# Who splits the weights from the up-projection on: GpSimd's share of the low parts goes to VectorE, VectorE's share of the high parts to ScalarE

### Which function is being tuned?

```python
x = x + g1 * out                                  # out = o @ w_out
h = rmsnorm(x, norm2_g) * (1 + sc2) + sh2
# conv_ffn
u = h @ w_up                                      # 1024 -> 2 x 2816
u = up[:, :-2] * conv_w[0] + up[:, 1:-1] * conv_w[1] + up[:, 2:] * conv_w[2] + conv_b
gate, val = jnp.split(u, 2, axis=-1)
x = x + g2 * ((silu(gate) * val) @ w_down)        # 2816 -> 1024
```

### What was edited?

Two lines, each one condition of who makes a part:

```diff
 def high_on_vector(i):
-    return OUT_AT <= i < SPLIT_LATE or i >= SPLIT_LATE and i % 8 in (2, 6)
+    return OUT_AT <= i < SPLIT_LATE
 
 def low_on_pool(i):
-    return OUT_AT <= i < SPLIT_LATE or i % 2 == 1 and (i >= OUT_AT or i < GATE_N + KT)
+    return OUT_AT <= i < SPLIT_LATE or i % 2 == 1 and i < GATE_N + KT
```

### What did one profiled run look like?

How to read it: one execution, slowest core, us unless ns; L and a number is a source line. 1 busy time by engine, 2 the same in 40 slices (tenths; PEclk the granted TensorE clock), 3 DMA queues, 4 the chain that set the end, 5 groups by cost and what they waited for, 6 DMA issues and landing times. The chain is left out here.

```text
span 562.8 us, 7961 instructions; the slowest of 8 cores (557.4 to 562.8 us)
## 1 busy us (share of the span) xinstructions
PE 485.3 (86%) x2881; PEld 407.6 (72%) x2881; DVE 409.1 (73%) x686; ACT 238.0 (42%) x456; POOL 176.6 (31%) x127
## 2 busy tenths in 40 slices
PE   0869899999999999999987667598988797878897
PEld 0224788888899888878855344597988797778896
DVE  2559796858998556019983444556999999999996
ACT  3644514420067525123243423335574655556620
POOL 0032230000010122033200022633756577577691
PEclk9979799999999999999998887687898999899999
DMA  7897577045669534013012323297366456556631
GB/s 236 297 298 246 164 219 249 0 151 179 209 188 319 190 127 152 22 65 101 3 71 83 114 84 114 84 295 273 113 222 212 166 191 215 194 159 221 223 110 45
DMA packets 26184, 92.90 MB, mean 165 GB/s; under 512 B 2836, under 2 KB 3732, under 8 KB 25632
## 3 DMA queue, kind: packets, MB, share of 16 engines
q1 hardware_dynamic: 25264, 90.41, 47.9%
q10 hardware_dynamic: 720, 1.45, 1.1%
q0 software_dynamic: 160, 0.52, 0.3%
HBM read 90.41 MB, written 1.96 MB: 164 GB/s over the span
## 5 line engine op out<-in xcount | busy, mean ns | idle before, releaser
L242 POOL TENSOR_TENSOR low_slices<-raw_slices,high_slices 128x512 fp32r<-128x512 f32 x31 | 50.7, 1648 | 119.1 <-DVE high_slices L233 74.4
L242 DVE TENSOR_TENSOR low_slices<-raw_slices,high_slices 128x512 fp32r<-128x512 f32 x72 | 53.3, 783 | 8.6 <-ACT high_slices L235 8.1
L242 POOL TENSOR_TENSOR more_low_slices<-raw_slices,more_high_slices 128x512 fp32r<-128x512 f32 x31 | 47.8, 1560 | 30.2 <-ACT more_high_slices L235 30.2
L235 ACT ACTIVATE high_slices<-raw_slices 128x512 fp32r<-128x512 f32 x85 | 49.7, 624 | 10.7 <-DMA raw_slices<-in_stream 5.3
L269 PE MATMUL fi_acc<-fi_h,high_slices 128*128 128x296 f32 x180 | 50.8, 366 | 1.8 <-DVE low_slices L242 1.8
L266 PE MATMUL fi_acc<-fi_h,low_slices 128*128 128x148 f32 x180 | 43.8, 248 | 9.1 <-DVE low_slices L242 9.1
L813 DVE SCALAR_TENSOR_TENSOR pj_mod_acc<-raw_slices,keep_csilu,pj_mod_acc 128x512 f32<-128x512 f32 x56 | 42.1, 751 | 11.3 <-DMA raw_slices<-in_stream 5.5
L269 PE MATMUL fi_acc<-fi_h,more_high_slices 128*128 128x296 f32 x172 | 48.0, 364 | 1.8 <-DVE more_low_slices L242 1.2
L266 PE MATMUL fi_acc<-fi_h,more_low_slices 128*128 128x148 f32 x172 | 41.6, 247 | 4.6 <-DVE more_low_slices L242 4.6
L266 PEld LDWEIGHTS fi_acc<-fi_h,low_slices 128*128 128x128 f32 x180 | 37.3, 209 | 10.2 <-DVE low_slices L242 10.2
L266 PEld LDWEIGHTS fi_acc<-fi_h,more_low_slices 128*128 128x128 f32 x172 | 35.5, 208 | 5.7 <-DVE more_low_slices L242 5.7
(11 more groups left out here) (314 smaller groups left out, 1408.2 us busy)
## 6 DMA issues: line engine op xcount, KB each, us to landing
raw_slices<-in_stream SPq DMA_DIRECT2D x129, 512.0 KB, 5.6
more_raw_slices<-in_stream SPq DMA_DIRECT2D x22, 512.0 KB, 5.0
tokens<-in_xT SPq DMA_DIRECT2D x4, 1024.0 KB, 12.8
mx_bias<-in_bias SPq DMA_DIRECT2D x16, 222.0 KB
fi_x<-in_x_own SPq DMA_DIRECT2D x1, 592.0 KB, 5.8
mx_state<-in_start SPq DMA_DIRECT2D x1, 516.0 KB, 3.9
out_new_state<-mx_state SPq DMA_DIRECT2D x1, 516.0 KB
out_new_v<-values SPq DMA_DIRECT2D x1, 512.0 KB
```

The source lines that it names most:

```text
L235: eng.activation(self.parts(i)[0], raw, ACT.Copy).then_inc(self.hi_act, 1)
L242: eng.tensor_tensor(lo, self.raw_at(PLACE["w", i]), hi.bitcast(F32), ALU.subtract)\
```

### How fast was the old version?

| | |
|---|---|
| median of 3 runs | 565.23 us (564.9 to 565.51) |
| the profiled execution: span of its slowest core (core 6) | 562.8 us |
| what the median lies above that span (the profiled execution has no other time of its own) | 2.4 us |
| spans of the eight cores | 557.4 to 562.8 us |
| busy over the span: TensorE matmuls, VectorE, ScalarE, GpSimd | 485.3, 409.1, 238.0, 176.6 us |
| DMA | 92.90 MB, mean 165 GB/s |

### What was predicted before the run?

VectorE was taken to bound the kernel, partly stalled by GpSimd's subtractions. 7.1 us before block 1, 19.2 in ten blocks and the rest in the final slices make 29.0 less, 533.8; plus 2.4, 536.2; range 530 to 549.

### Faster or slower?

Faster: a run takes 5.1% less time than it did.

The changed kernel takes **536.65 us** (median), 28.7 less than the 565.37 of the kernel before beside it; the ratio is 0.9487, with a 95% interval of 0.9472 to 0.9502. The forecast was 536.2. The median is over four executions; in one of them (573.6 us) the cores of one die ran at a lower clock, and such executions are left out of every ratio and of every median further down.

The account below looks back on a forecast made before the run.

Parts of the forecast that it names:

- What bounds the kernel: Up-projection and final slices: VectorE bounds, but 4.12 us of each 10.84 us block is stall beside GpSimd's subtractions.
- The block: Eight slices of the up-projection: 8.22 us clean VectorE work plus 0.7 stall, 8.92 against 10.84.
- low_g's stall: GpSimd's one remaining subtraction a block holds up VectorE in its run of low parts, by 0.7 us.
- Front: Stage start up to block 1: last columns 1.8 us earlier, block 1 at 410.3 instead of 417.38.
- End: Last 28 slices: TensorE sets the end at 1.00 us a slice, then a tail of 2.8 us.
- term of 1.3 for a stretch at half clock: TensorE, added to the end: one stretch of 3.5 us at half clock costs 1.3 us.
- the 29.0 of the sum: Whole stage: end of the profiled execution at 533.8 us against 562.8, 29.0 less.
- 2.4 had been carried over: Median lies 2.4 us above the profiled execution's span, added to 533.8 to give 536.2.
- Rival (a): Up-projection to end: low_g hides, clock holds at 1.00, TensorE alone decides, 530.8 us; chance 0.10.
- (b): Blocks: stall only half gone, through ScalarE's queue, low_g or data; 542 to 551 us; chance 0.20.
- (c): Blocks: long durations are VectorE's own, so added work makes it slower, 596 us; chance 0.06.
- (d): Whole kernel: no change, only possible through a new wait of exactly the gain; chance 0.02.

Follow-up runs that it names:

- the kernel with the low parts only: Against the kernel before, VectorE makes all low parts from slice 67 on but keeps the casts of every fourth slice: 548.5 us, ratio 0.9667.
- the kernel with the high parts only: Against the kernel before, ScalarE makes all high parts from slice 67 on, GpSimd keeps the odd low parts: 560.3 us, ratio 0.9872.

### Why the prediction came out right, point by point

- **What bounds the kernel**: right. VectorE's busy time was stall by four parts in ten, and by the doubled and the removed subtraction it was GpSimd's.
- **The block**: 8.92 forecast, 8.83 measured, 20.1 us in ten blocks where 19.2 were forecast. The term that was mis-sized is low_g's stall, 0.7 for 0.57. Its place was wrong too: I put it in the run of low parts, and it falls on the first left tap. By the whole-instruction rule of the Trainium skill ("SBUF — State Buffer", the reading of its diagram) it would have been 1.00, or 0.82, which the subtraction takes alone; the rows have 0.57, and that decides the price. A recorded duration includes latency, so the rows don't say how long VectorE was really locked out.
- **ScalarE**: right that it hides the two more high parts of each block: it is busy 7.16 a block, forecast 7.2, and its wait before silu is 0.66, forecast about 1. After the last block VectorE waits 1.04 once for its high part.
- **Front**: from the stage's first VectorE instruction to block 1 it was 53.2 (417.38 - 364.16) and is 45.8 (413.01 - 367.17): 7.4 less, forecast 7.1.
- **End**: from the last product to the end 33.3 (534.6 - 501.34) against 37.0, 3.7 less, forecast 2.7. TensorE sets it, as forecast. The term of 1.3 for a stretch at half clock did not come: the granted clock stands at 1.00 through the blocks, where it averaged 0.94. I had carried the old clock over into a kernel in which TensorE pauses far less. The term was also read too low: in the rows of before at half clock one pair follows the other by 0.46, not 0.40, so such a stretch would have cost 1.6:

```profile
449.98 0.33 PE L266 MATMUL fi_acc<-fi_h,low_slices 128*128 128x148 f32 x1
450.44 0.33 PE L266 MATMUL fi_acc<-fi_h,low_slices 128*128 128x148 f32 x1
```

- **What offset this**: the stage is 31.2 us shorter (7.4 + 20.1 + 3.7), 2.2 more than the 29.0 of the sum, the slowest core entered it 3.0 later than before, and the median lies 2.05 above that core's span, where 2.4 had been carried over. Together this is the 0.45 between 536.2 and 536.65; that it is so little is partly luck. In the other kernels' profiles the cores enter the stage between 360 and 368 us; what spreads them lies in code that no kernel here changed, and I did not look for it.
- **Rival (a)**, TensorE takes over, was nearer than its chance. I wrote that it idles a little each block. In fact it has no pause from 406 to 463 [windows above]: it did the first part of block 0 at half clock (0.50 from 395 to 398, 1.00 from 400 on), comes out of that block behind VectorE's low parts, and catches up. Only from then on does it wait, five times 0.65, once a block, until 499.7. Each wait puts its next pair off by 0.82, so about 4 us is all that a still faster VectorE could win in the blocks.
- **Rivals (b), (c) and (d)** fell. For (c) the prediction named the rule to take work off a saturated VectorE as the opposite of this change; it fails for the low parts because the engine was saturated with waiting. The prediction gave only half of what that section of the Trainium skill says ("Perfetto Trace Analysis", Optimizing Scalar/DVE Operations): it adds that GpSimd and VectorE share an SBUF read port, so that moving work between those two might not help, and the kernel with the low parts only, 3.3% faster for taking them back from GpSimd, agrees. The rule itself holds for the other half of the change: two casts a block moved to ScalarE are worth the 0.98 between 9.81 and 8.83.

### What carries over to other kernels?

Compare the shortest and the longest duration of the same instruction before believing that an engine is busy: if they fall into two groups, look what runs beside the long one. In the blocks of this kernel each subtraction given to GpSimd cost VectorE a stall, wherever it landed (a memset cost none), so a subtraction that VectorE does in 0.38 or 0.60 is better kept there than handed over at a stall of 0.57 or 1.0. And such stalls matter only where VectorE sets the end: fourteen of them in TensorE's last 28 slices changed nothing.

### What I had not expected of the hardware

GpSimd's subtraction does not always get its turn between two VectorE instructions. Where it began in the midst of four low parts in a row it waited through all of the remaining ones (2.53 us instead of 0.82), and in the kernel with the low parts only, where it began during the first low part behind a cast, it got in after that one (1.18 us). What decides between the two is open; I made no run for it.

TensorE's clock: the granted clock was 1.00 through eight blocks of the kernel with the low parts only, though TensorE waited 1.2 to 1.4 us once in each of them, and 0.94 in the kernel with the high parts only and in the kernel before, where its longest waits were 2.0 and 1.8 us and many blocks had a second one. The windows of those two:

```profile
425.20:503.70 78.50, 67.39 (x518) 64.71 (x517) 77.67 (x161) 49.49 (x104) 9.47 (x8) 1.00 0.69 215
```

```profile
427.00:511.60 84.60, 71.44 (x515) 68.78 (x514) 84.32 (x114) 57.88 (x121) 53.76 (x40) 0.94 0.62 199
```
